# FFN gate and up projections by seven block products in place of eight, in a two-layer trunk kernel

## The diff under test

The gate and the up weights of each chunk (8 k-blocks by 6 or 4 tiles of features; the chunks are now 6, 6, 6 and 4 tiles wide instead of 6, 6, 5 and 5) are cut into 2x2 blocks, and so are the activations (two token tiles by two halves of the 1024 channels). Seven products of blocks replace eight. Each product is four matmuls with 128 tokens stationary and 384 (or 256) weight columns moving, into a PSUM bank of its own. VectorE makes the combined weight blocks (four passes of 128x1536 or 128x1024 a chunk), once the combined activations `s1`, `s2`, `s3`, `s4`, and adds the seven products to the four result blocks (seven sums a chunk, one operand of each but the first from PSUM); ScalarE copies the first product out. The results lie with tokens on the partitions, so 44 transposes of 128x128 on TensorE and 11 copies on ScalarE turn them. The first expert chunk is loaded later, since its buffer now holds combined weights.

```diff
@@ -33,13 +33,34 @@
 SLOTS = 6
 LEAD_SLOTS = 4
 SLOT = 7168
-FFN_TILES = (6, 6, 5, 5)
+FFN_TILES = (6, 6, 6, 4)
 NFT = sum(FFN_TILES)
 PAIRS = NFT // 2
 STREAMED = 8
 PRODUCTS = ("a11 b11", "a12 b21", "s2 t2", "s1 t1", "s4 b22", "s3 t3", "a22 t4")
 PRODUCT_BANK = (4, 5, 2, 3, 0, 6, 7)
 STREAM_ORDER = (0, 1, 5, 6, 2, 3, 4)
+FFN_PRODUCTS = ("a11 b11", "a12 b21", "s2 t2", "s1 t1", "s3 t3", "s4 b22", "a22 t4")
+FFN_BANK = (4, 5, 6, 7, 2, 3, 0)
+FOLD_BANK = 1
+NM = 2 * len(FFN_TILES)
+FFN_SEQ = [(0, 0), (0, 1), (1, 0), (1, 1)] + [(m, i) for m in range(2) for i in range(2, 7)]
+FFN_SEQ += [(m, i) for m in range(2, NM) for i in range(7)]
+FFN_AT = {mi: n + 1 for n, mi in enumerate(FFN_SEQ)}
+SUMS = ("g11", "u2", "v", "u3", "g22", "g12", "g21")
+SUM_SEQ = [(0, "g11"), (1, "g11")] + [(m, v) for m in range(2) for v in SUMS[1:]]
+SUM_SEQ += [(m, v) for m in range(2, NM) for v in SUMS]
+SUM_AT = {mv: n + 1 for n, mv in enumerate(SUM_SEQ)}
+BANK_READ = (None, "g11", "u2", "g22", "u3", "g12", "g21")
+FOLDS = ("g11", "g22", "g12", "g21")
+BLOCK = {"g12": 0, "g11": 1, "g21": 2, "g22": 3}
 FH = FE // 2
 FJ = FH // 4
 NI = FH // P
...
@@ -146,13 +167,18 @@
         aT = part(arena, 0, NFT, S)
-        silu0 = part(arena, 5632, 2, S)
         band = part(arena, 6144, 4, S + P)
         usum = part(arena, 5632, BANK)
-        spare = [part(ring[5], 2048, 1920), part(ring[5], 3968, 1920),
-                 nrm[:, :, :].rearrange("p t d -> p (t d)")[:, 0:1920], part(ring[5], 0, 1920)]
+        comb_at = [(ring[4], 0), (ring[5], 2048)] * 3 + [(ring[4], 0), (ring[4], 3072)]
+        s1, s2 = (part(ring[0], 6144 + b, 4, P) for b in (0, 512))
+        s4 = part(ring[1], 6144, 4, P)
+        kept = [[part(t, at, 384) for t, at in where] for where in (
+            ((ring[4], 6144), (ring[4], 6528), (ring[1], 6656), (arena, 5632)),
+            ((ring[2], 6144), (ring[2], 6528), (ring[3], 6144), (ring[3], 6528)))]
+        spare = [nrm[:, :, :].rearrange("p t d -> p (t d)")[:, 0:1920], part(ring[5], 2048, 1920),
+                 part(ring[5], 3968, 1920), part(ring[5], 0, 1920)]
         poolT = part(arena, 0, KD, S)
...
@@ -338,7 +370,7 @@
         tiles = [sum(FFN_TILES[:j + 1]) for j in range(4)]
         read_by = [(qkv_done, 2), (qkv_done, 4), (qkv_done, 6), (proj_done, 1), (proj_done, 3)]
-        read_by += [(gu_done, tiles[j]) for j in range(4) for _ in range(2)]
+        read_by += [(ffn_done, FFN_AT[m, 6]) for m in range(NM)]
         read_by += [(pair_done, 3), (pair_done, 6), (prod_done, 7), (prod_done, 7), (mix_done, 2)]
         assert len(read_by) == C_MOE
...
@@ -346,6 +378,27 @@
             j = next(i for i in range(4) if f < tiles[i])
             return C_FFN + 8 + j, stream[C_FFN + 8 + j][0][:, f - tiles[j] + FFN_TILES[j], :]
+        def half_width(m):
+            return FFN_TILES[m // 2] * P // 2
+        def ffn_blocks(m):
+            w, n = stream[C_FFN + m][0], half_width(m)
+            t, at = comb_at[m]
+            blk = {"a11": hT[:, 0:4, 0:P], "a12": hT[:, 4:8, 0:P], "a21": hT[:, 0:4, P:S], "a22": hT[:, 4:8, P:S],
+                   "b11": w[:, 0:4, 0:n], "b12": w[:, 0:4, n:2 * n], "b21": w[:, 4:8, 0:n], "b22": w[:, 4:8, n:2 * n],
+                   "t1": part(t, at, 4, n), "t2": part(t, at + 4 * n, 4, n), "t4": part(t, at + 8 * n, 4, n),
+                   "s1": s1, "s2": s2, "s4": s4}
+            blk["s3"], blk["t3"] = blk["a21"], blk["b12"]
+            return blk
+        def ffn_bank(m, i):
+            return bank[FFN_BANK[i]][:, 0:half_width(m)]
+        def ffn_kept(m):
+            return [b[:, 0:half_width(m)] for b in kept[m % 2]]
         def pair_blocks(p):
...
@@ -406,8 +459,9 @@
                                  moe_w_router[0].rearrange("(k p) e -> p k e", p=P)).then_inc(bcast_in, 16)
                 if n >= LEAD_SLOTS:
                     sp.wait_ge(*read_by[n - LEAD_SLOTS])
-                if n == C_FFN + 6:
-                    sp.wait_ge(x_ready, T)
+                if n == C_POOL:
+                    sp.wait_ge(a_ready, PAIRS)
                     load_chunk(0, 0, 0)
                 if n == C_POOL:
                     sp.dma_start(scale_b, pool_scale[0:1, :].broadcast_to([P, D])).then_inc(full[n % LEAD_SLOTS], 16)
...
@@ -592,14 +646,41 @@
             for t in range(T):
                 norm(1, t)
             preload(ACT.Silu)
-            for u in range(NFT):
-                act.wait_ge(gu_done, u + 1)
-                if u >= 2:
-                    act.wait_ge(a_ready, u - 1)
-                nc.scalar.activation(silu0[:, u % 2, :], bank[u % 4][:, 0:S], ACT.Silu).then_inc(silu_ready, 1)
+            def keep_first(m):
+                act.wait_ge(ffn_done, FFN_AT[m, 0])
+                if m >= 2 and m % 2 == 0:
+                    act.wait_ge(h_ready, 2 * (m - 2) + 3)
+                nc.scalar.activation(ffn_kept(m)[0], ffn_bank(m, 0), ACT.Copy).then_inc(first_kept, 1)
+            def silu_gate(j, v):
+                g = ffn_kept(2 * j)[BLOCK[v]]
+                act.wait_ge(sum_ready, SUM_AT[2 * j, v])
+                nc.scalar.activation(g, g, ACT.Silu).then_inc(silu_ready, 1)
+            def keep_a(p):
+                act.wait_ge(atr_done, p + 1)
+                nc.scalar.activation(aT[:, 2 * p:2 * p + 2, :],
+                                     bank[FOLD_BANK][:, :].rearrange("p (a s) -> p a s", a=2),
+                                     ACT.Copy).then_inc(a_ready, 1)
+            for j in range(4):
+                keep_first(2 * j)
+                if j == 0:
+                    keep_first(1)
+                else:
+                    for p in range(3 * j - 3, 3 * j):
+                        keep_a(p)
+                for v in FOLDS:
+                    silu_gate(j, v)
+                if j >= 1:
+                    keep_first(2 * j + 1)
+            keep_a(9)
+            keep_a(10)
             preload(ACT.Sqrt)
             act.wait_ge(prod_done, 1)
-            act.wait_ge(a_ready, NFT)
+            act.wait_ge(a_ready, PAIRS)
             nc.scalar.activation(usum[:, :], bank[PRODUCT_BANK[0]][:, :], ACT.Copy).then_inc(usum_ready, 1)
             for t in range(T):
                 norm(2, t)
...
@@ -781,10 +862,69 @@
                 scores(u + 1, *UNITS[u + 1])
                 normalise(u, UNITS[u][1])
                 normalise(u + 1, UNITS[u + 1][1])
-            for t in range(T):
-                add_x(t, 0, proj_done, t + 2)
-                norm(1, t)
-                keep_hT(t, KD, 4, 2 * T)
+            def sub(dst, a, b):
+                return nc.vector.tensor_tensor(dst, a, b, ALU.subtract)
+            def combine_half(m, first, both=True):
+                b = ffn_blocks(m)
+                if first:
+                    r = ready_at[C_FFN + m]
+                    dve.wait_ge(full[r[0]], r[1])
+                    if m >= 2:
+                        dve.wait_ge(ffn_done, FFN_AT[min(m - 2, 4), 6])
+                    own.link(sub(b["t1"], b["b12"], b["b11"]))
+                    own.link(sub(b["t2"], b["b22"], b["t1"]))
+                else:
+                    if both:
+                        own.step(sub(b["t4"], b["b21"], b["t2"]))
+                    own.link(sub(b["t3"], b["b22"], b["b12"]))
+                dve.sem_inc(half_comb, 1)
+            def sum_block(m, v):
+                one, g11, u, g22 = ffn_kept(m)
+                i, dst, src, earlier = {"g11": (1, g11, one, None), "u2": (2, u, one, None), "v": (3, one, u, "u2"),
+                                        "u3": (4, u, u, "v"), "g22": (3, g22, u, "u3"), "g12": (5, one, one, "v"),
+                                        "g21": (6, u, u, "g22")}[v]
+                dve.wait_ge(ffn_done, FFN_AT[m, i])
+                if v == "g11":
+                    dve.wait_ge(first_kept, m + 1)
+                    if m % 2 and m >= 2:
+                        dve.wait_ge(atr_done, 3 * (m // 2))
+                if earlier:
+                    dve.wait_ge(sum_ready, SUM_AT[m, earlier])
+                nc.vector.tensor_tensor(dst, ffn_bank(m, i), src, ALU.add).then_inc(sum_ready, 1)
+            def multiply_gate(j, v):
+                h, g = ffn_kept(2 * j + 1)[BLOCK[v]], ffn_kept(2 * j)[BLOCK[v]]
+                dve.wait_ge(silu_ready, 4 * j + FOLDS.index(v) + 1)
+                dve.wait_ge(sum_ready, SUM_AT[2 * j + 1, v])
+                nc.vector.tensor_tensor(h, h, g, ALU.mult).then_inc(h_ready, 1)
+            dve.wait_ge(pv_done, 4)
+            combine_half(0, True)
+            b0 = ffn_blocks(0)
+            own.step(sub(b0["t4"], b0["b21"], b0["t2"]))
+            add_x(0, 0, proj_done, 2)
+            norm(1, 0)
+            keep_hT(0, KD, (4, 5, 1, 6), 2 * T)
+            combine_half(0, False, both=False)
+            add_x(1, 0, proj_done, 3)
+            norm(1, 1)
+            sum_block(0, "g11")
+            keep_hT(1, KD, (4, 5, 1, 6), 2 * T)
+            dve.wait_ge(hT_ready, 4 * T)
```

(138 more changed lines are left out.)

## What the kernel has to compute

```python
def swiglu(h, w_gate, w_up, w_down):
    return (jax.nn.silu(h @ w_gate) * (h @ w_up)) @ w_down
...
x = x + sliding_window_attention(rms_norm(x, attn_norm[j]), attn_w_qkv[j], attn_sinks[j], attn_w_o[j])
x = x + swiglu(rms_norm(x, ffn_norm[j]), ffn_w_gate[j], ffn_w_up[j], ffn_w_down[j])
...
x = x + pooling_mixer(rms_norm(x, pool_norm[j]), pool_w[j], pool_scale[j])
x = x + moe_swiglu(rms_norm(x, moe_norm[j]), moe_w_router[j], moe_w_gate[j], moe_w_up[j], moe_w_down[j])
```

## Baseline

| | |
|---|---|
| time, median of 3 runs | 1166.01 us (1164.84 to 1167.54) |
| the profiled execution | 1165.49 us, its span 1163.4 us |
| granted TensorE clock, mean | 0.998 of full |
| TensorE (PE) busy | 1141.8 us, 98% of the span |
| VectorE (DVE) busy | 232.4 us, 20% |
| ScalarE (ACT) busy | 129.6 us, 11% |
| share of PE in the chain that ended last | 90% |
| share of DMA in that chain | 7% |
| bytes moved, mean rate | 402.93 MB, 346 GB/s |

### One profiled run, no edit

How to read it: one execution, slowest core, us unless ns; L and a number is a source line. 1 busy time by engine, 2 the same in 40 slices (tenths; PEclk the granted TensorE clock), 3 DMA queues, 4 the chain that set the end, 5 groups by cost and what they waited for, 6 DMA issues and landing times.

```text
span 1163.4 us, 15171 instructions
## 1 busy us (share of the span) xinstructions
PE 1141.8 (98%) x6491; PEld 548.1 (47%) x6492; DVE 232.4 (20%) x475; ACT 129.6 (11%) x280; POOL 17.5 (2%) x59
## 2 busy tenths in 40 slices
PE   8999999999999999999999999999999999999996
PEld 7646888874473342353333335333333533333342
DVE  3542000046561110110111011011101101110102
ACT  1352000010030110000011000011100000110001
POOL 2300000000000000000000000000000000000000
PEclk9999999999999999999999999999999999999999
DMA  8434045534388999999999999999999999999995
GB/s 311 198 125 201 1 181 225 227 133 175 127 375 384 392 382 379 421 428 430 431 428 431 391 434 427 431 430 430 430 428 429 431 429 430 428 430 431 428 424 207
DMA packets 19414, 402.93 MB, mean 346 GB/s; under 512 B 3328, under 2 KB 3328, under 8 KB 4224
## 3 DMA queue, kind: packets, MB, share of 16 engines
q1 hardware_dynamic: 19328, 401.67, 82.0%
HBM read 400.61 MB, written 1.05 MB: 345 GB/s over the span
## 4 chain that ended last, share of the span: by engine, by line
PE 90%; DMA 7%; DVE 2%; ACT 1%; issue 0%; SPq 0%; DVEq 0%; ACTq 0%
PE bank L1494 32%; PE bank L1592 13%; PE bank L1268 13%; PE bank L1475 8%; PE bank L1294 6%; PE bank L1613 4%; DMA ring<-moe_w_up 3%; DMA ring<-moe_w_down 3%; PE bank L1226 2%; PE bank L1170 2%; PE bank L1454 1%; PE bank L1436 1%; PE bank L1556 1%; PE bank L1146 1%; PE bank L1346 1%; PE bank L1158 1%
## 5 line engine op out<-in xcount | busy, mean ns | idle before, releaser
L1494 PE MATMUL bank<-ring,arena 128*64 128x448 f32 x2048 | 391.3, 540 | 1.7 <-DMA ring<-moe_w_up 1.7
L1494 PEld LDWEIGHTS bank<-ring,arena 128*64 128x64 f32 x2048 | 144.7, 137 | 247.2 <-issue 244.4
L1592 PE MATMUL bank<-ring,arena 128*64 128x512 f32 x896 | 197.3, 595 | 3.3 <-DVE arena L1056 1.8
L1268 PE MATMUL bank<-ring 128*128 128x256 f32 (+1 forms) x768 | 152.8, 362 | 0.0
L1268 PEld LDWEIGHTS bank<-ring 128*128 128x128 f32 x768 | 136.0, 190 | 17.0 <-issue 0.5
L1592 PEld LDWEIGHTS bank<-ring,arena 128*64 128x64 f32 x896 | 63.8, 137 | 125.1 <-issue 119.3
L1475 PE MATMUL bank<-ring,arena 128*32 128x448 f32 x1024 | 99.7, 541 | 0.0
L1017 DVE TENSOR_TENSOR arena<-bank,arena 128x448 f32<-128x448 f32 x32 | 20.0, 625 | 332.6 <-PE bank L1494 332.6
L1475 PEld LDWEIGHTS bank<-ring,arena 128*32 128x32 f32 x1024 | 31.5, 110 | 66.6 <-issue 66.6
L1613 PE MATMUL bank<-ring,arena 128*32 128x512 f32 x448 | 51.8, 594 | 0.0
L1067 DVE COPY arena<-bank 64x512 f32<-64x512 f32 x8 | 5.6, 695 | 229.1 <-PE bank L1592 229.1
(11 more groups left out here) (201 smaller groups left out, 612.1 us busy)
## 6 DMA issues: line engine op xcount, KB each, us to landing
ring<-moe_w_gate SPq DMA_DIRECT2D x32, 3584.0 KB, 23.5
ring<-moe_w_up SPq DMA_DIRECT2D x32, 3584.0 KB, 27.3
ring<-moe_w_down SPq DMA_DIRECT2D x29, 3584.0 KB, 27.2
ring<-ffn_w_gate SPq DMA_DIRECT2D x2, 3072.0 KB, 10.1
ring<-ffn_w_up SPq DMA_DIRECT2D x2, 3072.0 KB, 10.6
ring<-ffn_w_down SPq DMA_DIRECT2D x2, 3072.0 KB, 14.4
ring<-moe_w_down SPq DMA_DIRECT2D x3, 2048.0 KB, 31.9
ring<-ffn_w_gate SPq DMA_DIRECT2D x2, 2560.0 KB, 13.4
```

Source lines behind the costliest of these rows:

```text
L1268: last = mm(bank[u % 4][:, half * S + ts.start:half * S + ts.stop], w[:, k, f:f + P], hT[:, k, ts], start=k == 0, stop=k == KD - 1)
L1494: last = mm(bank[2 * (j % 2) + up][64 * h:64 * h + 64, 0:FJ], xg[:, k, side:side + BASE], w[:, k, h, :], start=k == 0, stop=k == KD - 1)
L1592: last = mm(bank[2][64 * h:64 * h + 64, :], hg[:, i0 + i, half * BASE:half * BASE + BASE], w[:, i, h * BANK:h * BANK + BANK], start=d == 0 ...
```

## Expected

PE's sum was taken to set the end: 20.3 us of matmuls saved less 6.0 us of transposes, net 14.3 us. Expected 1152 us, 8 times in 10 between 1149 and 1158; chance of faster 0.94.

## On the chip

The kernel now needs 1.4% less time.

The kernel after takes 1149.99 us (median of 4 runs, 1148.58 to 1151.88) against 1166.24 us before (4 runs); the ratio is 0.9862, 95% interval 0.9849 to 0.9875, which is 14.6 to 17.6 us less. The profiled execution took 1151.88 us, its span is 1150.2 us, the granted TensorE clock 0.998.

The account below looks back on a forecast made before the run.

Parts of the forecast that it names:

- PE alone bounds the stage: Gate and up matmuls, then down projection: PE never idle for 148.85 us and 66.09 us, so PE's sum counts.
- The matmuls: Gate and up stage on PE: 152.9 us of matmuls replaced by 132.6 us, saving 20.3 us.
- The transposes: Added on TensorE to turn the results: 44 at 0.136 us each, giving back 6.0 us.
- the start: Stage start: second token tile's combined activations need about 4 us after its transposes, while PE has 5.2 us of products.
- VectorE stays hidden: Gate and up chunks: VectorE's new passes and sums take some 12 us a chunk, against 18 us of PE.
- A pass over 1536 columns: One VectorE pass in the gate and up stage: estimated 2 us, three times 0.692 us for 512 columns.
- VectorE's list holding PE up: In each of eight chunks, PE held about 4 us: 32 us lost against 14 gained, 1184 us; chance of slower 0.03.
- the expert layer moves forward whole: After the FFN: events moving with PE ask for it; PE waited for its weights only once, 1.7 us.

## Looking back

### Why the prediction was right

The main cause, outright: TensorE (PE) alone set the length of the gate and up stage and does so still, and the stage has an eighth fewer matmul columns. With the work of the eighth product put back the kernel took 1168.01 us, against 1149.99 us without it and 1166.24 us before.

- **That PE alone bounds the stage.** Right. Once past the start of the stage PE had no idle time before or after, and with the eighth product put back 18.9 us of extra matmuls lengthened the stage by 18.9 us.
- **The matmuls, forecast 20.3 us less (152.9 to 132.6).** Nearly right: 19.9 us. The pace of a 384 column record was interpolated as 0.323 us between 0.216 (256 columns) and 0.429 (512); the trace has 2.58/8 = 0.3225, and the products of the stage sum to 132.5 us. The old side was 152.4, not 152.9: 148.85 us in the chain and 32 short records at about 0.11 us done before it. The forecast had added the busy times of two groups, which also count where first and last records overlap their neighbours (the 32 short records stand in the timeline as 3.73 us). Of the 19.9 us, 18.9 are the eighth product; the other 1.0 is the wider moving blocks, which carry the same columns in fewer records (with all eight products 151.4 us, against 152.4).
- **The transposes, forecast 6.0 us.** Mis-sized: they cost 4.8 us. The price of 0.136 us each was read from a group of eight (1.09 us) that PE began after being idle. Between products eight take 0.87 us, as the same transposes did when the change put products ahead of them without a gap. The other 0.22 us were the start of an idle PE, not the price of a transpose. With all 44 done twice the kernel took 1155.27 us, and its trace was 4.8 us longer from the start of the stage to the end of the down projection.
- **A term that was left out: the start.** The forecast gave the start of the stage no gain. Before, PE had 3.5 us of matmuls to fill the 3.9 us in which the second token tile was normed; now it has 5.2 us, and the gap is closed. With the 0.22 us of those first transposes that is 0.6 us more gain. Sum: 19.9 - 4.8 + 0.6 = 15.7 us, where the two chains differ by 15.6; 14.3 had been forecast. The transposes (1.2 us) and the start (0.6) erred in one direction and the matmuls (0.4) in the other; what is left of that, 1.4 us, is most of the way from the 1152 us forecast to the 1150 measured.
- **That VectorE stays hidden.** Right, and with room: it gained 80.9 us of work, and 22 us of repeated passes on top left the time at 1149.69 us. A pass over 1536 columns was estimated at 2 us, three times the 0.692 us of 512 columns; it takes 1.753 us. One over 1024 columns takes 1.220, so 512 columns more cost 0.53 us each time, and some 0.16 of the 0.692 us are a fixed cost. The Trainium skill ("VectorE: DVE Perf Modes", section "The TRN2 errata — SBUF-src ops pay a fixed extra latency per instruction") has (N + 151)/0.96 ns for such an addition in float32. By that formula a subtraction of 1536 columns would take an estimated 1757 ns; the trace agrees with 1753.
- **The way it could have been slower, VectorE's list holding PE up.** It did not happen, but the mechanism is real: with 67 us of repeated passes PE waited for 23.9 us and the kernel took 1182.65 us in one run. The room is about 45 us of VectorE time in this stage: 44.6 us are idle, and 67 less 45 is close to the wait.
- **That the expert layer moves forward whole.** Right. From the end of the down projection to the end of the span it took 841.2 us before and 841.5 us after. The forecast rested on one wait of PE for expert weights, of 1.7 us; that reading missed a second, of 1.4 us, for the experts' down weights. After, the two were 1.4 and 1.9 us, 3.3 in place of 3.1, so the conclusion stands. With the kernel before and only the first expert load moved behind the gate and up stage, the time was 1165.76 us, ratio 0.9999.

### What to carry to other kernels

Where one engine has no idle time in a stage and the stage's successors are triggered by it, the gain is a sum over that engine's list: count columns at the pace of back-to-back records, and take the price of an inserted operation from a place where the engine arrives busy. Work moved to another engine is free at most up to that engine's idle time in the stage, not up to its idle time in the kernel; here 22 us more fitted into 45 us, and 67 us did not.

Seven products for eight shorten TensorE's work alone, so a gain is to be looked for in a stage that TensorE bounds; a stage bound by another engine was not run here. What turned the results back cost about a quarter of the saving (4.8 of 19.9 us); that is worth counting before the combinations are.

### What was not expected of the hardware

The overrun of VectorE cost more than its waits. With the combining passes made four times and 23.9 us of PE waiting for VectorE the stage grew by 33.5 us, and eight records of 384 columns took 4.23 us after a wait of 2.18 us, and 2.85 us in the next product. In this stage the waits for another engine were thus dearer on TensorE than their own length: the mean granted clock was 0.83 in the ten microseconds behind the longest of them, a wait of 5.1 us, and 1.00 in the ten after that. Of the 9.6 us beyond the waits the lower clock accounts for an estimated 6.8 (five windows of the stage at 0.83 to 0.92). It was one run of one kernel, so the size is not to be taken over.
